# A home at 116 KiB for the last key tile, gate biases sent behind the mLSTM's values, and the last weight blocks taken half by half, in a hybrid decoder layer on 8 cores

## The chip, the cores and the metric

The kernel runs on the 8 cores of one Trainium2 chip. Each core computes 64 of the 512 tokens and writes its own part of the output; no core waits for another. The metric is the device time of the slowest core, in microseconds.

## The reference, cut to what matters

```python
def layer(x, c):                       # x (512, 1024), float32
    sh1, sc1, g1, sh2, sc2, g2 = split(silu(c) @ mod_w + mod_b, 6)
    h = rmsnorm(x, norm1_g) * (1 + sc1) + sh1
    z = h @ w_in + b_in                # S5 input, mLSTM q/k, values, gates, attention q/k/v, 3 branch gates
    y = sigmoid(g_s5) * (s5(u) @ up_s5) + sigmoid(g_m) * (mlstm(...) @ up_m) + sigmoid(g_f) * (fox(...) @ up_f)
    x = x + g1 * (y @ w_out)
    h = rmsnorm(x, norm2_g) * (1 + sc2) + sh2
    x = x + g2 * ((silu(h @ w1) * (h @ w3)) @ w2)
    return rmsnorm(x, final_g)
```

`s5` is a diagonal state space, `mlstm` a matrix memory with input and forget gates, `fox` causal attention with a forget gate. The branch gates are three blocks of 1024 columns of `z`.

## The kernel before, in words

**Weights.** Every weight matrix is cut into units of 384 or 512 KB, in the order in which TensorE uses them: `("fk", 2)` is the third key tile of the attention, `("mv", 0)` to `("mv", 3)` the mLSTM's value weights, `("g", 0)` to `("g", 23)` the branch gates' rows (8 for each branch), then `up`, `out`, `w1`, `w3` and `w2`. There are 135 units. SyncE sends them one after the other (`load`, L549 to L570), each into a home of 4 KiB per partition. A home that held a unit before is awaited by that unit's number in `w_mm`, the count of units multiplied; a home that held something else is awaited by the event that frees it. The queue is in order: whoever waits holds all that follow. The homes come in stages (`STAGE_SLOTS`), and `STAGE_JOIN` is the place in the list of units at which a stage's homes join the ring. `EARLY_UNITS` and `LENT_UNIT` have homes of their own.

**Modulation weights.** The last four of the six modulation blocks are 32 slabs of 512 KB: eight are sent by SyncE, 24 in pairs by GpSimd (L671). VectorE multiplies each by the silu of `c` and sums along the row (L1098), counting in `s_slabd`. A pair's buffer is sent again when its slabs have been added. Some unit homes lie in memory that a slab uses first; three of them wait for all 32.

**Program of TensorE.** It goes through 17 steps (`STEPS`): each is one window product over all 512 tokens (`window`), then some gate or query units for its own 64 tokens (`own`), with the small matmuls of the mixers between them. Then come the up projections, the output projection, the FFN's groups, and `w2` block by block. Where a product has to be ready early in one half of its columns, `by_quarters` runs the blocks of each part first for one column half and then for the other: `parts` are the first blocks of these parts, and the blocks from the last entry on form the last part. A core's 64 tokens stand twice, on the two halves of the partitions, each for 512 of the 1024 columns, so a quarter step is two matmuls of 256 columns.

**Gate biases.** Bank 2 of PSUM holds the first branch's gate product and later the third's. VectorE adds the bias (`gate_bias`), which counts `s_g`; TensorE begins the third branch, `("g", 16)`, when the first sum is read. The biases' tile lies at 154 to 160 KiB, over the homes of `("fk", 2)` and `("g", 6)`.

Of the kernel before, what the change touches and what calls it, by code (L numbers as in the profile page):

```python
# [20 lines left out]
ALU = mybir.AluOpType  # L21
# [12 lines left out]
NF = FF // P  # L34
# [69 lines left out]
HALF = D // 2  # L104
# [18 lines left out]
for _u in UNITS:  # L123
    if _u not in DONE:
# [16 lines left out]
               [124.25 + 4 * i for i in range(5)] + [104.25],  # L141
               [154.0, 158.0, 162.0], [104.25]]
STAGE_JOIN = [0, 32, 46, 60, 65, 69, 80]
(RING_STAGE, S5_STAGE, MASK_STAGE, KEY_STAGE, SCORE_STAGE, SLAB_STAGE, LAST_STAGE,
 EARLY_STAGE, LENT_STAGE) = range(len(STAGE_SLOTS))
SLOT_KIB = [_kib for _stage in STAGE_SLOTS for _kib in _stage]
STAGE_FIRST = [sum(len(_stage) for _stage in STAGE_SLOTS[:_n]) for _n in range(len(STAGE_SLOTS))]
SLOT, ROUND, BEFORE, STAGE = {}, {}, {}, {}

EARLY_UNITS = {("f", 0): 0, ("g", 0): 1, ("g", 1): 2, ("fk", 2): 0, ("g", 6): 1, ("g", 7): 2}  # L150
LENT_UNIT = ("mv", 2)


def _assign_slots():

    queue = []
    user, rounds, stage_of = {}, {}, {}
    for n, u in enumerate(UNITS):
        for stage, join in enumerate(STAGE_JOIN):
            if n == join:  # L160
                new = [STAGE_FIRST[stage] + i for i in range(len(STAGE_SLOTS[stage]))]
                queue = new + queue
                stage_of.update({slot: stage for slot in new})
        if u in EARLY_UNITS or u == LENT_UNIT:
            stage = LENT_STAGE if u == LENT_UNIT else EARLY_STAGE
            slot = STAGE_FIRST[stage] + EARLY_UNITS.get(u, 0)
            stage_of[slot] = stage
        else:
            slot = min(queue, key=lambda i: DONE[user[i]] if i in user else 0)
            queue.remove(slot)  # L170
            queue.append(slot)
        rounds[slot] = rounds.get(slot, 0) + 1
        SLOT[u], ROUND[u], BEFORE[u], STAGE[u] = slot, rounds[slot], user.get(slot), stage_of[slot]
        user[slot] = u
# [28 lines left out]
LOADS_BEFORE.update({STAGE_FIRST[SLAB_STAGE] + _n: 2 for _n in range(3)})  # L203
LOADS_BEFORE[STAGE_FIRST[LAST_STAGE]] = 1

# [5 lines left out]
def build(nc, t_in, out):  # L211
    es = ExitStack()
    with es:
# [52 lines left out]
        rtok = sm("token_rstd", [1])  # L266
# [108 lines left out]
        loaded = [sem(f"slot_loaded{i}") for i in range(STAGE_FIRST[EARLY_STAGE])]  # L375
        loaded += [loaded[STAGE_FIRST[SLAB_STAGE] + n] for n in range(3)] + [loaded[STAGE_FIRST[LAST_STAGE]]]
        s_pair = [sem(f"slab_pair_loaded{i}") for i in range(len(PAIR_KIB))]
# [149 lines left out]
        def _(sy):  # L527
# [21 lines left out]
            def load(u):  # L549
# [4 lines left out]
                elif STAGE[u] == LENT_STAGE:  # L554
                    sy.wait_ge(s_slabd, 3)
                elif STAGE[u] == S5_STAGE:
                    sy.wait_ge(s_ymm, 1)
# [156 lines left out]
        def _(act):  # L714
# [61 lines left out]
            def gate_tanh(b):  # L776
                act.wait_ge(s_g, b + 1)
                A(gates[:, b], gates[:, b], ACT.Tanh, scale=0.5).then_inc(s_gt, 1)
# [81 lines left out]
            act.dma_start(wq[:], t_in["wq"]).then_inc(s_mixw, 16)  # L860
            act.dma_start(gates[:], t_in["gate_bias"]).then_inc(s_gbias, 16)
            act.dma_start(wglu[:], t_in["wglu"]).then_inc(s_mixw, 16)
# [12 lines left out]
            A(pm[:], pm[:], ACT.Exp).then_inc(s_me, 1)  # L875
            gate_tanh(0)
            act.wait_ge(s_glu, 2)
            A(pb[:].rearrange("p i t -> p (i t)"), ps[7][:, 0:2 * TOK], ACT.Tanh, scale=0.5).then_inc(s_glut, 1)
            gate_tanh(1)
            act.wait_ge(s_mvar, 1)  # L880
# [67 lines left out]
        def _(dve):  # L948
# [3 lines left out]
            def link(ins):  # L952
                steps[0] += 1
                ins.then_inc(dve_step, 1)
                dve.wait_ge(dve_step, steps[0])
# [207 lines left out]
            def slabs(q0, q1):  # L1163
                for q in range(q0, q1):
                    add_slab(q)
# [37 lines left out]
            def forget_rows():  # L1203
# [10 lines left out]
                link(V.tensor_tensor(rt[0:MH, :], rt[0:MH, :], negpad[0:MH, :], ALU.add))  # L1214
                link(V.tensor_tensor(rt[0:MH, :], rt[0:MH, :], fcum[0:MH, :], ALU.subtract))
                link(V.tensor_tensor_scan(negm[:], rt[0:MH, :], rt[0:MH, :], 0.0, ALU.max, ALU.max))
                link(V.tensor_tensor(rt[32:36, :], negm[:], fcum[0:MH, :], ALU.add))
# [73 lines left out]
            value_out(10)  # L1291
            gate_bias(0)
            value_out(11)
# [17 lines left out]
            value_out(12)  # L1311
            slabs(22, 24)
            gate_bias(1)

# [110 lines left out]
            for half in range(2):  # L1425
# [5 lines left out]
                if half:  # L1431
                    V.scalar_tensor_tensor(out=sq2rows[:, cols], in0=x2rows[:, cols], scalar=1.0, in1=x2rows[:, cols],
                                           op0=ALU.mult, op1=ALU.mult, accum_out=ssq[:, 1:2]).then_inc(s_sq, 1)
                link(V.tensor_tensor(x2gain[:, cols], x2rows[:, cols], gain_rows[:, cols], ALU.mult))
            dve.wait_ge(s_std, 3)
            V.reciprocal(rtok[:], rtok[:]).then_inc(s_x1g, 1)
            dve.wait_ge(s_x1g, 2)
            V.tensor_scalar(fin[:, 0:HALF // 2], x2gain[:, 0:HALF // 2], rtok[:, 0:1], None, ALU.mult).then_inc(s_fin, 1)


        @block.tensor
        def _(pe):
# [418 lines left out]

            by_quarters(W2_BANK, [(a[:, f], ("w2", f)) for f in range(NF)], list(range(NF - 2)), act_blocks)
            pe.wait_ge(s_diag, 1)
# [129 lines left out]
```

## Time and profile before

| | us |
|---|---|
| median of 3 runs | 335.92 |
| lowest and highest | 320.63, 337.42 |
| the profiled execution | 321.71 |
| span of its slowest core (core 1) | 320.2 |
| spans of the 8 cores | 314.7 to 320.2 |

The profiled execution's own time is 1.5 us over the span, which runs from the first to the last instruction of the slowest core. In that span TensorE is busy 296.1 us, VectorE 164.6, ScalarE 74.8 and GpSimd 43.6, and 97.78 MB are moved. The rows further down are of this execution and, where nothing else is said, of core 1.

### The profile page before, as it was taken

The numbers are of one execution on the slowest core, as the hardware profiler recorded it, in microseconds if no ns is written. First come the engines' busy times: TensorE is split into PE (matmuls) and PEld (weight loads), VectorE is DVE, ScalarE is ACT, GpSimd is POOL, SyncE is SP. The second block draws the span as 40 slices with busy tenths as digits, with TensorE's granted clock in tenths as the row PEclk, the third lists the DMA queues.
The fourth block names the chain that finished last, engine by engine and source line by source line (L and its number), as shares of the span: only waits on it lengthen the run. The fifth ranks groups of instructions, "written<-read, shape, count | busy, mean of one in ns | idle before, by whom it ended". The sixth has DMA issues, their size and how long they took to land.

```text
span 320.2 us, 4385 instructions; the slowest of 8 cores (314.7 to 320.2 us)
## 1 busy us (share of the span) xinstructions
PE 296.1 (92%) x1346; PEld 144.2 (45%) x1346; DVE 164.6 (51%) x368; ACT 74.8 (23%) x145; POOL 43.6 (14%) x86
## 2 busy tenths in 40 slices
PE   8898767799999999999999999999999999999873
PEld 2243222354923344455585454553553333455432
DVE  4479777999999748980546765314051000000004
ACT  1744333344042531000400420131110101212001
POOL 1530000685400010020000001010022000000000
PEclk9999999999788899889999888899889889889986
DMA  5999999999989979999999999999999999999950
GB/s 136 299 350 329 333 324 345 312 334 335 339 270 277 300 251 290 331 325 317 340 339 321 346 331 321 313 272 312 335 335 330 337 319 331 344 331 335 312 184 33
DMA packets 28319, 97.78 MB, mean 305 GB/s; under 512 B 3285, under 2 KB 4383, under 8 KB 27274
## 3 DMA queue, kind: packets, MB, share of 16 engines
q1 hardware_dynamic: 22610, 81.21, 77.2%
q0 software_dynamic: 3520, 12.85, 12.4%
q10 hardware_dynamic: 2168, 3.46, 3.9%
q8 instruction: 11, 0.18, 0.3%
q14 instruction: 10, 0.08, 0.2%
HBM read 96.72 MB, written 0.26 MB: 303 GB/s over the span
## 4 chain that ended last, share of the span: by engine, by line
PE 66%; DMA 16%; SPq 7%; DVE 4%; issue 3%; ACT 2%; DVEq 0%; ACTq 0%
PE bank L1522 25%; PE bank L1494 15%; PE bank L1511 12%; DMA mod<-in_mod_first 11%; DMA slot_rows<-in_w 6%; SPq L570 4%; SPq L578 2%; PE bank L1662 2%; PE bank L1596 1%; PE bank L1586 1%; PE bank L1700 1%; PE bank L1699 1%; ACT hkr L794 1%; PE bank L1671 1%; PE bank L1450 1%
## 5 line engine op out<-in xcount | busy, mean ns | idle before, releaser
L1522 PE MATMUL bank<-slot_rows,h 128*64 128x512 f32 x224 | 56.9, 644 | 1.7 <-PE bank L1494 1.0
L1494 PE MATMUL bank<-slot_values,h 128*128 128x384 f32 x128 | 47.6, 530 | 0.0
L1511 PE MATMUL bank<-h,slot 128*128 128x512 f32 x80 | 37.2, 620 | 3.0 <-DVE uj L1174 3.0
L1098 DVE SCALAR_TENSOR_TENSOR slab_pair<-slab_pair,cfb 128x1024 f32<-128x1024 f32 x24 | 28.9, 1244 | 11.9 <-DMA slab_pair<-in_mod_late 11.9
L1522 PEld LDWEIGHTS bank<-slot_rows,h 128*64 128x64 f32 x224 | 17.9, 145 | 36.6 <-issue 36.5
L1494 PEld LDWEIGHTS bank<-slot_values,h 128*128 128x128 f32 x128 | 25.8, 206 | 18.6 <-issue 10.8
L1469 PE MATMUL bank<-h,slot 128*128 128x512 f32 x48 | 22.5, 604 | 6.1 <-ACT h L747 5.9
L1522 PE MATMUL bank<-slot_rows,a 128*64 128x256 f32 x176 | 23.5, 408 | 2.9 <-DMA slot_rows<-in_w 2.8
L1511 PEld LDWEIGHTS bank<-h,slot 128*128 128x128 f32 x80 | 15.3, 196 | 23.2 <-issue 23.1
L1421 DVE TENSOR_TENSOR atok<-sil,bank 128x512 f32<-128x512 f32 (+1 forms) x3 | 1.9, 643 | 41.8 <-PE bank L1522 41.8
L671 POOL DMA_DIRECT2D slab_pair<-in_mod_late x12 | 8.7, 728 | 103.1 <-DVE slab_pair L1098 95.5
L1098 DVE SCALAR_TENSOR_TENSOR mod<-mod,cfb 128x1024 f32<-128x1024 f32 x16 | 19.0, 1222 | 7.4 <-DMA mod<-in_mod_first 7.4
L1522 PEld LDWEIGHTS bank<-slot_rows,a 128*64 128x64 f32 x176 | 13.1, 144 | 13.2 <-issue 8.7
L1522 PE MATMUL bank<-slot_gate_query,h 128*64 128x384 f32 x96 | 19.1, 550 | 0.0
L1469 PEld LDWEIGHTS bank<-h,slot 128*128 128x128 f32 x48 | 8.5, 189 | 20.2 <-issue 20.2
L1450 PE MATMUL bank<-ones 128*128 128x512 f32 x30 | 16.1, 677 | 1.4 <-POOL ones L605 1.4
L1428 DVE TENSOR_TENSOR x_rows<-bank,gate_rows 128x256 f32<-128x256 f32 x2 | 0.8, 424 | 26.9 <-PE bank L1522 26.7
L1522 PEld LDWEIGHTS bank<-slot_gate_query,h 128*64 128x64 f32 x96 | 7.2, 150 | 11.3 <-issue 11.3
L655 POOL DMA_DIRECT2D u<-uj x8 | 4.5, 580 | 37.7 <-DVE uj L1174 37.7
L1450 PEld LDWEIGHTS bank<-ones 128*128 128x128 f32 x30 | 6.0, 212 | 8.0 <-issue 8.0
L1098 DVE SCALAR_TENSOR_TENSOR slab<-slab,cfb 128x1024 f32<-128x1024 f32 x8 | 9.3, 1222 | 0.0
L1460 PE MATMUL bank<-sqx,ones 128*128 128x512 f32 x16 | 7.8, 611 | 1.2 <-ACT sqx L731 1.2
(283 smaller groups left out, 349.8 us busy)
## 6 DMA issues: line engine op xcount, KB each, us to landing
slot_rows<-in_w SPq DMA_DIRECT2D x54, 512.0 KB, 18.1
slot_rows<-in_w_in SPq DMA_DIRECT2D x24, 512.0 KB, 17.3
slab_pair<-in_mod_late POOLq DMA_DIRECT2D x12, 1024.0 KB, 12.1
mod<-in_mod_first SPq DMA_DIRECT2D x8, 1024.0 KB, 23.7
slot_gate_query<-in_w SPq DMA_DIRECT2D x16, 384.0 KB, 16.6
slab<-in_mod_late SPq DMA_DIRECT2D x8, 512.0 KB, 17.5
slot_rows<-in_up SPq DMA_DIRECT2D x8, 512.0 KB, 28.1
slot_rows<-in_out SPq DMA_DIRECT2D x8, 512.0 KB, 27.1
```

The costliest lines, as they stand in the source:

```text
L570: sy.dma_start(unit_view(u)[:], source(u)).then_inc(loaded[SLOT[u]], 16)
L578: sy.dma_start(mod1[:, k], t_in["mod_first"][k]).then_inc(s_mod0[k], 16)
L655: pool.dma_start(u4[32 * j:32 * j + 32, b::4, :], uj[32 * b:32 * b + 32, :, j, :]).then_inc(s_u4[1], 16)
L671: pool.dma_start(slab_pair[PAIR_SLOT[r]][:], t_in["mod_late"][LATE[g] - 2, k:k + 2].rearrange("k p d -> p k d")).then_inc(s_pair[PAIR_SLOT ...
L1098: return V.scalar_tensor_tensor(out=src, in0=src, scalar=1.0, in1=cfb[:], op0=ALU.mult, op1=ALU.mult, accum_out=modc[:, i:i + 1])
L1450: mm(ps[WARM_BANK][:], ones[:], ones[:].unsqueeze(1).broadcast_to([P, 4, P]), start=True, stop=True)
L1460: mm(ps[7][:], ones[:], sqx[:, k % 2], start=(k == 0), stop=(k == KB - 1)).then_inc(s_sqm, 1)
L1469: ins = mm(ps[step_bank(s)][:], unit_view(STEPS[s])[:, k], h[:, k], start=(k == 0), stop=(k == KB - 1))
L1494: ins = mm(ps[step_bank(s)][:, 0:MW], h[:, k, i * P:(i + 1) * P], unit_view(u)[:, k % VK], start=(k == 0), stop=(k == KB - 1))
L1511: ins = mm(ps[step_bank(s)][:], unit_view(u)[:, k], h[:, k], start=(k == 0), stop=(k == KB - 1))
L1522: ins = mm(ps[bank][TOK * e:TOK * e + TOK, 0:n], tokens, unit_view(u)[:, e, c0:c0 + n], start=first, stop=last)
L1662: ins = mm(ps[4 + q][:, c0:c0 + TOK], cx[:, tile, j * P:(j + 1) * P], qk[:, e, :], start=(n == 0), stop=(n == len(parts) - 1))
```

## The change

**Homes.** `("fk", 2)` goes to a stage of its own at 116.25 KiB, where the sixth slab was, and waits for six slabs instead of the gate-row unit `("f", 0)`. `("mv", 0)` takes its old home at 154 KiB. So the ring has a home more from there on: the next stages join one unit later, and the units from `("mv", 1)` to `("up", 6)` each move on by a home. The running maximum of the mLSTM, `negm`, lies in the new home too, so VectorE waits for `("fk", 2)` to be multiplied before it writes there.

**Gate biases.** With the value weights at 154 KiB until the value product ends, ScalarE sends the biases later, after the mLSTM's exponential, and VectorE adds the first of them later.

**The tail.** The last part of `w2` is two blocks (20 and 21) instead of three. VectorE no longer multiplies the first half by the final gain on its own, but together with the token's scale.

```diff
+               [154.0, 158.0, 162.0], [104.25], [116.25]]
+STAGE_JOIN = [0, 33, 47, 60, 65, 69, 80]
+EARLY_UNITS = {("f", 0): (EARLY_STAGE, 0), ("g", 0): (EARLY_STAGE, 1), ("g", 1): (EARLY_STAGE, 2),
+               ("mv", 0): (EARLY_STAGE, 0), ("g", 6): (EARLY_STAGE, 1), ("g", 7): (EARLY_STAGE, 2),
+               ("mv", 2): (LENT_STAGE, 0), ("fk", 2): (ROWS_STAGE, 0)}
...
                     sy.wait_ge(s_slabd, 3)
+                elif STAGE[u] == ROWS_STAGE:
+                    sy.wait_ge(s_slabd, 6)
...
             act.dma_start(wq[:], t_in["wq"]).then_inc(s_mixw, 16)
-            act.dma_start(gates[:], t_in["gate_bias"]).then_inc(s_gbias, 16)
             act.dma_start(wglu[:], t_in["wglu"]).then_inc(s_mixw, 16)
...
             A(pm[:], pm[:], ACT.Exp).then_inc(s_me, 1)
-            gate_tanh(0)
+            act.wait_ge(w_mm, DONE[("mv", 0)])
+            act.dma_start(gates[:], t_in["gate_bias"]).then_inc(s_gbias, 16)
             act.wait_ge(s_glu, 2)
             A(pb[:].rearrange("p i t -> p (i t)"), ps[7][:, 0:2 * TOK], ACT.Tanh, scale=0.5).then_inc(s_glut, 1)
+            gate_tanh(0)
             gate_tanh(1)
...
+                dve.wait_ge(w_mm, DONE[("fk", 2)])
                 link(V.tensor_tensor_scan(negm[:], rt[0:MH, :], rt[0:MH, :], 0.0, ALU.max, ALU.max))
...
-            gate_bias(0)
             value_out(11)
...
             slabs(22, 24)
+            gate_bias(0)
             gate_bias(1)
...
-                link(V.tensor_tensor(x2gain[:, cols], x2rows[:, cols], gain_rows[:, cols], ALU.mult))
+                    link(V.tensor_tensor(x2gain[:, cols], x2rows[:, cols], gain_rows[:, cols], ALU.mult))
...
-            V.tensor_scalar(fin[:, 0:HALF // 2], x2gain[:, 0:HALF // 2], rtok[:, 0:1], None, ALU.mult).then_inc(s_fin, 1)
+            V.scalar_tensor_tensor(out=fin[:, 0:HALF // 2], in0=x2rows[:, 0:HALF // 2], scalar=rtok[:, 0:1],
+                                   in1=gain_rows[:, 0:HALF // 2], op0=ALU.mult, op1=ALU.mult).then_inc(s_fin, 1)
...
-            by_quarters(W2_BANK, [(a[:, f], ("w2", f)) for f in range(NF)], list(range(NF - 2)), act_blocks)
+            by_quarters(W2_BANK, [(a[:, f], ("w2", f)) for f in range(NF)], list(range(NF - 1)), act_blocks)
```

The load queue, from the last key tile (`in_fk`) to the first up projection units (`in_up`), before the change; `in_w_in` are gate units, `in_mv` and `in_fv` value units:

```order
L570 DMA slot_194<-in_fk 128x1024 [waits unit_multiplied]
L570 DMA slot_rows<-in_w_in 128x1024 [waits unit_multiplied] x2
L570 DMA slot_values<-in_mv 128x768 [waits unit_multiplied] x2
L570 DMA slot_values<-in_mv 128x768 [waits slab_added]
L570 DMA slot_values<-in_mv 128x768 [waits unit_multiplied]
L570 DMA slot_rows<-in_w_in 128x1024 [waits unit_multiplied] x3
L570 DMA slot_rows<-in_w_in 128x1024 [waits s5_y_accumulated] x5
L570 DMA slot_values<-in_fv 128x768 [waits s5_y_accumulated] x4
L570 DMA slot_rows<-in_w_in 128x1024 [waits s5_y_accumulated] x3
L570 DMA slot_rows<-in_w_in 128x1024 [waits unit_multiplied] x2
L570 DMA slot_rows<-in_w_in 128x1024 [waits fox_forget_row,conv_ready,token_rows_transposed] x3
L570 DMA slot_rows<-in_up 128x1024 [waits unit_multiplied] x8
```

The load queue from the same key tile on, after the change:

```order
L573 DMA slot_198<-in_fk 128x1024 [waits slab_added]
L573 DMA slot_rows<-in_w_in 128x1024 [waits unit_multiplied] x2
L573 DMA slot_values<-in_mv 128x768 [waits unit_multiplied] x2
L573 DMA slot_values<-in_mv 128x768 [waits slab_added]
L573 DMA slot_values<-in_mv 128x768 [waits unit_multiplied]
L573 DMA slot_rows<-in_w_in 128x1024 [waits unit_multiplied] x4
L573 DMA slot_rows<-in_w_in 128x1024 [waits s5_y_accumulated] x4
L573 DMA slot_values<-in_fv 128x768 [waits s5_y_accumulated] x4
L573 DMA slot_rows<-in_w_in 128x1024 [waits s5_y_accumulated] x4
L573 DMA slot_rows<-in_w_in 128x1024 [waits unit_multiplied] x2
L573 DMA slot_rows<-in_w_in 128x1024 [waits fox_forget_row,conv_ready,token_rows_transposed] x2
L573 DMA slot_rows<-in_up 128x1024 [waits fox_forget_row,conv_ready,token_rows_transposed]
```

The key tile waits for slabs, four gate units instead of three wait for units multiplied ahead of the S5 output, and everything behind stands one unit further up to the last `up` units.

VectorE, from the fourth value tile (`vm`) to slabs 24 and 25, before the change; `pb` and `ys` are the S5 output's gate:

```order
L1231 TENSOR_TENSOR vm<-bank,bv 128x4x96 [waits value_tile_product,mixer_weights_loaded]
L1098 SCALAR_TENSOR_TENSOR slab_pair_371,modc<-slab_pair_371,cfb 128x1024 [waits slab_pair_loaded1] x2
L1239 TENSOR_TENSOR gates<-bank,gates 128x512 [waits unit_multiplied,gate_biases_loaded]
L1317 SCALAR_TENSOR_TENSOR pb<-pb,y_89 128x64 [waits s5_glu_tanh]
L1317 SCALAR_TENSOR_TENSOR pb<-pb,y_89 128x64
L1321 TENSOR_SCALAR ys<-pb 128x4x16 [waits dve_step]
L1321 TENSOR_SCALAR ys<-pb 128x4x16
L1098 SCALAR_TENSOR_TENSOR slab_pair_372,modc<-slab_pair_372,cfb 128x1024 [waits slab_pair_loaded2] x2
```

VectorE at the same place, after the change:

```order
L1236 TENSOR_TENSOR vm<-bank,bv 128x4x96 [waits value_tile_product,mixer_weights_loaded]
L1102 SCALAR_TENSOR_TENSOR slab_pair_376,modc<-slab_pair_376,cfb 128x1024 [waits slab_pair_loaded1] x2
L1244 TENSOR_TENSOR gates<-bank,gates 128x512 [waits unit_multiplied,gate_biases_loaded] x2
L1322 SCALAR_TENSOR_TENSOR pb<-pb,y_89 128x64 [waits s5_glu_tanh]
L1322 SCALAR_TENSOR_TENSOR pb<-pb,y_89 128x64
L1326 TENSOR_SCALAR ys<-pb 128x4x16 [waits dve_step]
L1326 TENSOR_SCALAR ys<-pb 128x4x16
L1102 SCALAR_TENSOR_TENSOR slab_pair_377,modc<-slab_pair_377,cfb 128x1024 [waits slab_pair_loaded2] x2
```

Both gate sums now stand together behind slabs 22 and 23, and slabs 24 and 25 stand behind them.

VectorE at the end, from the first half of the output rows to the output, before the change:

```order
L1428 TENSOR_TENSOR x_rows<-bank,gate_rows 128x256 [waits rows_copied,first_column_quarters_multiplied]
L1429 TENSOR_TENSOR x_rows<-x_rows 128x256 [waits dve_step]
L1434 TENSOR_TENSOR x_times_gain<-x_rows,final_gain_rows 128x256 [waits residual_half_ready]
L1428 TENSOR_TENSOR x_rows<-bank,gate_rows 128x256 [waits dve_step,unit_multiplied]
L1429 TENSOR_TENSOR x_rows<-x_rows 128x256 [waits dve_step]
L1432 SCALAR_TENSOR_TENSOR squared_rows,token_square_sums<-x_rows 128x256 [waits residual_half_ready]
L1434 TENSOR_TENSOR x_times_gain<-x_rows,final_gain_rows 128x256
L1436 RECIPROCAL token_rstd<-token_rstd 128x1 [waits dve_step,std_of_norms_ready]
L1438 TENSOR_SCALAR fin<-x_times_gain,token_rstd 128x256 [waits x1_scaled]
```

VectorE over the same stretch, after the change:

```order
L1433 TENSOR_TENSOR x_rows<-bank,gate_rows 128x256 [waits rows_copied,first_column_quarters_multiplied]
L1434 TENSOR_TENSOR x_rows<-x_rows 128x256 [waits dve_step]
L1433 TENSOR_TENSOR x_rows<-bank,gate_rows 128x256 [waits residual_half_ready,unit_multiplied]
L1434 TENSOR_TENSOR x_rows<-x_rows 128x256 [waits dve_step]
L1437 SCALAR_TENSOR_TENSOR squared_rows,token_square_sums<-x_rows 128x256 [waits residual_half_ready]
L1439 TENSOR_TENSOR x_times_gain<-x_rows,final_gain_rows 128x256
L1441 RECIPROCAL token_rstd<-token_rstd 128x1 [waits dve_step,std_of_norms_ready]
L1443 SCALAR_TENSOR_TENSOR fin<-x_rows,token_rstd,final_gain_rows 128x256 [waits x1_scaled]
```

The gain of the first half has gone from between the two halves into the last instruction.

## Rows read from the trace of the kernel before

**Rows 1.** Page, the span in 40 slices of 8 us: DMA share in tenths, GB/s.

```profile
DMA  5999999999989979999999999999999999999950
GB/s 136 299 350 329 333 324 345 312 334 335 339 270 277 300 251 290 331 325 317 340 339 321 346 331 321 313 272 312 335 335 330 337 319 331 344 331 335 312 184 33
```

**Rows 2.** Chain that ended last, 305 to 320 us: start, us, what.

```profile
292.80 18.51 DMA slot_rows<-in_w
...
311.45 0.77 PE bank L1522 x4
...
317.24 0.51 ACT fin L944
```

**Rows 3.** Waits of the load queue, 60 to 116 us: total, times, longest.

```profile
SPq L551 <- PE bank L1511: 23.2, 4, 8.4
SPq L551 <- PE bank L1507: 13.4, 1, 13.4
```

**Rows 4.** Timeline of the load queue, 80 to 105 us: start, us, what.

```profile
90.77 0.33 SPq L570 DMA_DIRECT2D slot<-in_fk  x1
92.84 0.80 SPq L570 DMA_DIRECT2D slot_rows<-in_w_in  x2
```

**Rows 5.** Two stretches: busy time of each engine, granted clock, DMA share, GB/s.

```profile
112.00:114.00 2.00, 2.00 (x9) 0.55 (x8) 0.00 (x0) 0.69 (x1) 0.15 (x1) 0.81 0.22 46
206.00:208.00 2.00, 2.00 (x7) 1.15 (x6) 0.34 (x2) 1.08 (x2) 0.00 (x0) 0.81 0.66 244
```

**Rows 6.** Waits of the load queue, 186 to 230 us.

```profile
SPq L567 <- DVE slab_pair L1098: 12.7, 1, 12.7
SPq L551 <- PE bank L1522: 6.3, 2, 5.8
```

**Rows 7.** Timeline of VectorE, 76 to 79 us: the sixth slab.

```profile
77.45 1.22 DVE L1098 SCALAR_TENSOR_TENSOR slab<-slab,cfb 128x1024 f32<-128x1024 f32 x1
```

**Rows 8.** DMA issues, 191 to 193 us: KB each, us to landing; VectorE, 202 to 207 us.

```profile
slab_pair<-in_mod_late POOLq DMA_DIRECT2D x1, 1024.0 KB, 12.3
...
203.96 1.23 DVE L1098 SCALAR_TENSOR_TENSOR slab_pair<-slab_pair,cfb 128x1024 f32<-128x1024 f32 x1 [3.20 <-DMA slab_pair<-in_mod_late]
```

**Rows 9.** Timelines of VectorE and TensorE: running maximum, last key tile.

```profile
125.54 1.21 DVE L1216 TENSOR_TENSOR_SCAN negm<-rt 4x512 f32<-4x512 f32 x1
...
116.12 7.13 PE L1511 MATMUL bank<-h,slot 128*128 128x512 f32 x16
```

**Rows 10.** Timeline of TensorE, 158 to 175 us.

```profile
159.26 1.94 PE L1522 MATMUL bank<-slot_rows,h 128*64 128x512 f32 x8 [0.51 <-PE bank L1494]
...
172.74 1.94 PE L1522 MATMUL bank<-slot_rows,h 128*64 128x512 f32 x8
```

**Rows 11.** DMA issues: gate biases on cores 1 and 7, a pair at 142 us.

```profile
gates<-in_gate_bias ACTq DMA_DIRECT2D x1, 768.0 KB, 13.3
...
gates<-in_gate_bias ACTq DMA_DIRECT2D x1, 768.0 KB, 11.1
...
slab_pair<-in_mod_late POOLq DMA_DIRECT2D x1, 1024.0 KB, 17.3
```

**Rows 12.** Timeline of VectorE, 168 to 177 us.

```profile
170.76 0.69 DVE L1239 TENSOR_TENSOR gates<-bank,gates 128x512 f32<-128x512 f32 x1
...
175.09 1.23 DVE L1098 SCALAR_TENSOR_TENSOR slab_pair<-slab_pair,cfb 128x1024 f32<-128x1024 f32 x1 [2.88 <-DMA slab_pair<-in_mod_late]
```

**Rows 13.** Timelines of TensorE and VectorE behind the last landing.

```profile
311.45 2.33 PE L1522 MATMUL bank<-slot_rows,a 128*64 128x256 f32 x16 [0.50 <-DMA slot_rows<-in_w]
...
313.37 0.42 DVE L1434 TENSOR_TENSOR x_times_gain<-x_rows,final_gain_rows 128x256 f32<-128x256 f32 x1
313.96 0.43 DVE L1428 TENSOR_TENSOR x_rows<-bank,gate_rows 128x256 f32<-128x256 f32 x1 [0.17 <-DVE x_times_gain L1434]
...
315.03 0.42 DVE L1432 SCALAR_TENSOR_TENSOR squared_rows<-x_rows 128x256 f32<-128x256 f32 x1
...
317.25 0.35 DVE L1438 TENSOR_SCALAR fin<-x_times_gain,token_rstd 128x256 f32<-128x256 f32 x1
```

More of the change, by code:

```diff
@@ L141 @@
                [124.25 + 4 * i for i in range(5)] + [104.25],
-               [154.0, 158.0, 162.0], [104.25]]
-STAGE_JOIN = [0, 32, 46, 60, 65, 69, 80]
+               [154.0, 158.0, 162.0], [104.25], [116.25]]
+STAGE_JOIN = [0, 33, 47, 60, 65, 69, 80]
 (RING_STAGE, S5_STAGE, MASK_STAGE, KEY_STAGE, SCORE_STAGE, SLAB_STAGE, LAST_STAGE,
- EARLY_STAGE, LENT_STAGE) = range(len(STAGE_SLOTS))
+ EARLY_STAGE, LENT_STAGE, ROWS_STAGE) = range(len(STAGE_SLOTS))
 SLOT_KIB = [_kib for _stage in STAGE_SLOTS for _kib in _stage]
@@ L148 @@
 SLOT, ROUND, BEFORE, STAGE = {}, {}, {}, {}
-EARLY_UNITS = {("f", 0): 0, ("g", 0): 1, ("g", 1): 2, ("fk", 2): 0, ("g", 6): 1, ("g", 7): 2}
-LENT_UNIT = ("mv", 2)
+EARLY_UNITS = {("f", 0): (EARLY_STAGE, 0), ("g", 0): (EARLY_STAGE, 1), ("g", 1): (EARLY_STAGE, 2),
+               ("mv", 0): (EARLY_STAGE, 0), ("g", 6): (EARLY_STAGE, 1), ("g", 7): (EARLY_STAGE, 2),
+               ("mv", 2): (LENT_STAGE, 0), ("fk", 2): (ROWS_STAGE, 0)}
 def _assign_slots():
@@ L163, in _assign_slots @@
                 stage_of.update({slot: stage for slot in new})
-        if u in EARLY_UNITS or u == LENT_UNIT:
-            stage = LENT_STAGE if u == LENT_UNIT else EARLY_STAGE
-            slot = STAGE_FIRST[stage] + EARLY_UNITS.get(u, 0)
+        if u in EARLY_UNITS:
+            stage, home = EARLY_UNITS[u]
+            slot = STAGE_FIRST[stage] + home
             stage_of[slot] = stage
@@ L203 @@
 LOADS_BEFORE.update({STAGE_FIRST[SLAB_STAGE] + _n: 2 for _n in range(3)})
-LOADS_BEFORE[STAGE_FIRST[LAST_STAGE]] = 1
+LOADS_BEFORE.update({STAGE_FIRST[LAST_STAGE] + _n: 1 for _n in range(2)})
 def bcast(ap, n):
@@ L375, in build @@
         loaded = [sem(f"slot_loaded{i}") for i in range(STAGE_FIRST[EARLY_STAGE])]
-        loaded += [loaded[STAGE_FIRST[SLAB_STAGE] + n] for n in range(3)] + [loaded[STAGE_FIRST[LAST_STAGE]]]
+        loaded += [loaded[STAGE_FIRST[SLAB_STAGE] + n] for n in range(3)] + [loaded[STAGE_FIRST[LAST_STAGE] + n] for n in range(2)]
         s_pair = [sem(f"slab_pair_loaded{i}") for i in range(len(PAIR_KIB))]
```

## The prediction, made before the changed kernel was run

> **What bounds the kernel now.** I read the whole-span slices first [rows 1]. TensorE and the DMA engines are both at nine tenths or more almost everywhere, so shares settle nothing, and the stages have to be told apart by which wait ends last. The chain of waits does that [rows 2]: through the middle it is TensorE with small gaps, and its last long piece is a transfer, 18.51 us of second-FFN weights that land at 311.31. After that stand one burst of matmuls, some VectorE and ScalarE work, and the store. So TensorE's order sets when things are released in the middle, and the DMA engines, full at about 335 GB/s from 224 us on [rows 1], set the end. Two things can move the time: bytes that are moved earlier and stay ahead until the end, or a shorter chain behind the last landing.
>
> Next I looked for idle DMA time. There are two places. The first is from 88 to 128 us, where the rates are 270, 277, 300, 251 and 290 GB/s [rows 1]. Inside it, 112 to 114 us falls to 46 GB/s [rows 5]. The reason is the load queue, which issues in order: it waits 13.4 us for the gate-row matmuls and 23.2 us, at most 8.4 at once, for window products [rows 3], then for the S5 output, and the last key tile is not sent before 90.77 [rows 4]. The second place is about 206 to 216 us. Before it the load queue waits 12.7 us for the last slab to be added [rows 6].
>
> **The new home and what follows it.** The last key tile, `("fk", 2)`, now waits for six slabs. The sixth is done by VectorE at 77.45 + 1.22 = 78.7 us [rows 7], so the tile is sent some 12 us earlier than at 90.77. The queue then stands at the next unit, `("g", 6)`, which still waits for `("g", 0)`: that load was issued at 92.84 [rows 4] and still will be. So the wait changes its name and not its end. What is won is one home. The value tiles behind it find theirs free, `("g", 8)` takes the wait on the first key tile, and every load up to the wait on the S5 output stands one place further: 512 KB more are in flight when the queue runs dry at 112 us. At 335 GB/s that is 524288 B / 335 GB/s = 1.56 us of the hole filled.
>
> Does it last until the end? TensorE does not wait for these loads, so its times stay. Further on, the load queue stops three times for events that TensorE or VectorE set: 5.8 us, at `("w1", 2)`, for the matmuls on the gate unit that holds its home, 12.7 us for the last slab [rows 6], then for the attention output. From `("up", 7)` on every unit waits for the same event in both versions. When the slab wait ends, two additions after 203.96 [rows 8] and so at about 206.3, both have issued the same set. The extra 1.56 us then only empties the queues 1.56 us sooner: in the kernel before, 206 to 208 us already shows a DMA share of 0.66 [rows 5], so nothing is left over that could start earlier. For the advance to last, the last slab would have to come earlier. Its pair took 12.3 us to land and VectorE began on it at 203.96 [rows 8], so it was sent at about 191.7, when the pair two before it, slabs 26 and 27, was used up. That moment belongs to VectorE's row of normalisations behind TensorE's attention scores, which the change does not touch. I take 0 us here; the bounds are 0 and -1.56 us.
>
> **The new wait on VectorE.** The running maximum now waits until the last key tile is multiplied. It ran at 125.54 with that tile's matmuls over at 116.12 + 7.13 = 123.25 [rows 9]. Both follow from the end of the S5 output on TensorE, so they keep their distance, 2.3 us. The wait costs nothing; if the cover were gone, the rest of that routine and the convolutions would queue behind it. I take 0.
>
> **The gate biases.** Their transfer moves on ScalarE from before the output gate's tanh to after the mLSTM's exponential, and waits until the value product is finished. TensorE's last value matmuls release at about 159.2 (own unit at 159.26) [rows 10]. The transfer took 13.3 us on this core, where the queue had the 288 KB query weights in front of it, and 11.1 us on core 7 [rows 11]. Alone in its queue I take 11.1 to 13.3, nearest to these rows: landing at 170.3 to 172.5. VectorE, which used to add the first bias long before, reaches that step after slabs 22 and 23, at 170.76 [rows 12], and needs 0.69 us. So the sum is ready between 171.5 and 173.2. TensorE asks for it when it begins `("g", 16)`, at 172.74 [rows 10]: the stall lies between 0 and 0.5 us. Behind the waiting addition on VectorE are the other bias, the S5 gate and slabs 24 and 25. Those waited 2.88 us for their transfer anyway and began at 175.09 [rows 12]. The S5 gate took 175.09 - 2.88 - 170.76 - 0.69 = 0.76 us, so even a landing at 172.5 leaves VectorE free at 172.5 + 2 x 0.69 + 0.76 = 174.6, before that. I take 0 us. The farthest row for this price is a slab pair sent at about 142 us that needed 17.3 us [rows 11]: 159.2 + 17.3 + 0.69 = 177.2, a stall of 4.5 us. Since TensorE's scores time the last slab, such a stall would go through to the end.
>
> **The tail.** Behind the last landing TensorE did one quarter step of the last block and then three of the second column half, 2.33 us for four steps of which the first was 0.75 to 0.77 [rows 2, 13], so (2.33 - 0.75) / 3 = 0.53 us each. Now block 19 runs both halves while the next block is still on its way, and two steps remain: they end at 311.45 + 0.75 + 2 x 0.53 = 313.26 in place of 313.78. VectorE's second half began at 313.96, right behind the gain multiplication of the first half, which ran from 313.37 to 313.79 [rows 13]. Only because the change drops that multiplication as well does the shorter TensorE part count: VectorE can take up the second half where that multiplication stood, at 313.37, and TensorE's end at 313.26 leaves 0.1 us for the release. That is 0.59 us sooner than 313.96. The price is paid at the end: the first half's output now needs a multiplication with two tensors, 0.42 us as in the squares' row, in place of 0.35 [rows 13]. It runs beside ScalarE's other half, 0.51 us from 317.24 [rows 2], which still ends last by 0.08 us. Sum of the tail: -0.59 us.
>
> On that price the Trainium skill (VectorE: DVE Perf Modes, section "Mode 2×_2P — use both read ports for one tensor") speaks against the change: a float32 tensor_scalar may run at twice the pace of an operation with two tensors. By it, the new form would cost an estimated doubling of the old one's 0.35 us, 0.70 us, end at 317.95 behind ScalarE's 317.75, and the tail would win 0.39 us instead of 0.59. The rows say 0.42 against 0.35, so most of this short operation is not streaming, and the rows decide.
>
> **The sum.** The profiled execution took 321.71 us, a span of 320.2 and 1.5 around it. 321.71 + 0 + 0 + 0 - 0.59 = 321.1 us. The three runs shown have a median of 335.92 and a lowest of 320.63; the profiled one belongs to the lowest. I forecast for an execution like it. Less than 2% either way is about what a measurement of this kernel can tell from no change.
>
> **The rivals.**
> - The advance lasts. The 0.5 MB ahead empties the load queue sooner, the last pair shares less and lands earlier, and the slab wait ends earlier by as much. For it: a pair sent into an idle stretch could land faster. Against it: the load queue still has bytes in flight after 206, behind the pair's landing [rows 5, 8]. Time: 321.1 - 1.56 = 319.5 us.
> - The gate biases come late and TensorE stalls before `("g", 16)`. This is the slower side: it begins to cost from a transfer longer than 172.74 - 0.69 - 159.2 = 12.8 us, and from 13.4 us on it outweighs the tail. At 13.3 us it costs 0.5 us (321.6), at 17.3 us 4.5 us (325.6, slower than before). For it: core 1's own row is over 12.8. Against it: that row had another transfer ahead in its queue.
> - Every hole of the first stage closes. The five slices lack 65 + 58 + 35 + 84 + 45 = 287 GB/s against 335, 2.3 MB, 6.9 us: 321.1 - 6.9 = 314.2 us. Against it: the waits on `("g", 0)`, the key tiles and the S5 output are all still there.
> - The change does not do what it says, because the sixth slab is late; it would leave only the tail's part, the same 321.1.
>
> The Trainium skill (DMA: Bandwidth & Descriptors, section "Queues, rings and completion order") says that each DMA engine takes turns between the queues that have work. By that a pair beside one busy queue would get half of 335 GB/s, an estimated 6.3 us, and the gate biases would be early. The rows do not agree: the pair took 12.3 us.
>
> **How the numbers follow.** The forecast, with 0 to 0.5 us of stall, 0.74; the advance lasts, wholly or in part, 0.12; biases later than that 0.10; all holes closed 0.02; other harm 0.02. Faster by over 2% (below 315.3) is the closing of all holes alone: 0.02. Slower by over 2% would take a stall of 7 us: 0.03. Within 2%: 0.95. The likeliest case's own range is 320.3 to 322.2. The range begins at 319.2, below the lasting advance, and would end at 325.6; because two of three runs shown lay at 336 to 337, whatever this change does, and their median too, I let it reach 337.0.
>
> **What would show it.** In the new profile: the last key tile sent near 79 us and the load queue's long wait moved to `("g", 6)`; a smaller hole at 112 to 114 us, and a larger one before the slab wait ends, near 206 us; TensorE at `("g", 16)` without an idle time over 0.6 us; from the last landing to the second half of VectorE's rows 2.06 us instead of 313.96 - 311.31 = 2.65. The prediction is wrong if the last slab is added before 205 us with TensorE's times as they are, or if the end moves by more than 2 us.

## The result and the profile after

The changed kernel took 318.92 us (median; 317.38 to 336.84), the kernel before 320.57 in the same passes (319.41 to 337.42). The ratio is 0.9945, with a 95% interval of 0.993 to 0.9961: about 1.8 us shorter. The forecast was 321.1 with no measurable change. In some executions neighbouring cores run in pairs at a granted clock of about 0.8 to 0.9 and end up to some 25 us later, so these executions are left out of the ratios, and where a mean over undisturbed cores is given below it takes the cores with a mean granted clock of at least 0.96.

First the clock, core by core, of the changed kernel: span, then mean granted TensorE clock. Lines that name no core are of the slowest one, here core 0; in the trace before it was core 1.

```profile
core 0: 315.8 us, clock 0.984
core 1: 315.5 us, clock 0.981
...
core 4: 312.3 us, clock 0.992
```

The profiled execution of the kernel before had 0.906 to 0.951 on its eight cores. That is not the change: a later profiled execution of the kernel before had 0.975 to 0.993 on six of its cores, and two with one small part changed had 0.966 to 0.987 on all eight. So the two traces differ in the clock too, and what belongs to the change has to be sorted out by experiments.

The slices of the span answer to [rows 1]: DMA share in tenths, GB/s.

```profile
DMA  6999999999999999999999999999999999999930
GB/s 139 293 350 335 336 318 340 314 342 334 327 333 298 304 268 329 324 327 336 329 323 337 322 341 333 342 330 315 333 327 343 334 320 331 319 340 335 319 131 33
```

The first hole is smaller: 333, 298, 304, 268 and 329 GB/s where 270, 277, 300, 251 and 290 stood. The second, 272 from 208 us on, is gone. The load queue's waits, 60 to 116 and 186 to 230 us (line, what it waits for: total, times, longest), and its timeline (start, us) show why; they answer to [rows 3, 4, 6].

```profile
SPq L552 <- PE bank L1517: 23.1, 4, 8.4
SPq L552 <- PE bank L1528: 15.3, 8, 11.5
...
SPq L570 <- DVE slab_pair L1102: 12.9, 1, 12.9
```

```profile
78.35 0.33 SPq L573 DMA_DIRECT2D slot<-in_fk  x1
90.62 1.25 SPq L573 DMA_DIRECT2D slot_rows<-in_w_in  x2
```

The last key tile is sent at 78.35 us, 12 us earlier, and the long wait, 11.5 us, now stands at `("g", 6)`, sent at 90.62. The wait for the last slab is as long as before, 12.9 us against 12.7. Two stretches, answering to [rows 5], and the last two slabs, to [rows 8]:

```profile
112.00:114.00 2.00, 1.92 (x54) 1.31 (x44) 1.21 (x3) 0.87 (x5) 0.72 (x1) 1.00 1.05 270
206.00:208.00 2.00, 2.00 (x13) 1.06 (x14) 0.00 (x0) 1.89 (x7) 0.34 (x2) 1.00 1.05 418
```

```profile
198.10 1.23 DVE L1102 SCALAR_TENSOR_TENSOR slab_pair<-slab_pair,cfb 128x1024 f32<-128x1024 f32 x1 [4.97 <-DMA slab_pair<-in_mod_late]
...
199.26 1.22 DVE L1102 SCALAR_TENSOR_TENSOR slab_pair<-slab_pair,cfb 128x1024 f32<-128x1024 f32 x1
```

The DMA share at 206 us is full, where a larger hole was forecast; the last slab is added at 200.5, not 206.3. TensorE at `("g", 16)`, on the slowest core and then on core 1, answers to [rows 10]: the number in brackets is the idle time ahead, and what ended it.

```profile
168.87 1.94 PE L1528 MATMUL bank<-slot_rows,h 128*64 128x512 f32 x8 [1.89 <-DVE gates L1244]
```

```profile
169.89 3.28 PE L1528 MATMUL bank<-slot_rows,h 128*64 128x512 f32 x8 [3.90 <-DVE gates L1244]
```

TensorE does stall for the gate bias, up to 3.90 us; over the eight cores it is 1.6 us in the mean. The first pair of additions, and the slabs ahead of them on VectorE:

```profile
165.74 1.22 DVE L1102 SCALAR_TENSOR_TENSOR slab_pair<-slab_pair,cfb 128x1024 f32<-128x1024 f32 x1 [3.01 <-DMA slab_pair<-in_mod_late]
...
168.03 1.28 DVE L1244 TENSOR_TENSOR gates<-bank,gates 128x512 f32<-128x512 f32 x2
```

The biases were sent at 153.2 and landed 10.9 us later, at 164.1. So on this core it is not their transfer that TensorE waited for but VectorE's order: the addition stands behind slabs 22 and 23, whose pair came at 165.7. The tail, to compare with [rows 2, 13], in the chain and on VectorE:

```profile
289.95 17.99 DMA slot_rows<-in_w
...
308.08 0.67 PE bank L1528 x4
...
312.90 0.51 ACT fin L948
```

```profile
309.96 0.42 DVE L1433 TENSOR_TENSOR x_rows<-bank,gate_rows 128x256 f32<-128x256 f32 x1 [0.17 <-DVE x_rows L1434]
...
312.91 0.49 DVE L1443 SCALAR_TENSOR_TENSOR fin<-x_rows,token_rstd,final_gain_rows 128x256 f32<-128x256 f32 x1
```

From the last landing, 289.95 + 17.99 = 307.94, to the second half of the rows are 2.02 us; 2.06 was forecast, 2.65 stood before.

### The profile page after: what moved, and what is told of

Read it like the earlier page. It is cut to its first block, busy times and chain, and to the rows that moved or that the text cites. A ratio compares the mean times of both kernels' runs of the same rounds, so it can differ in the third digit from the quotient of the medians.

```text
span 315.8 us, 4385 instructions; the slowest of 8 cores (311.2 to 315.8 us)
## 1 busy us (share of the span) xinstructions
PE 279.7 (89%) x1346; PEld 136.7 (43%) x1346; DVE 164.3 (52%) x367; ACT 74.6 (24%) x145; POOL 43.8 (14%) x86
## 3 DMA queue, kind: packets, MB, share of 16 engines
q0 software_dynamic: 3520, 12.85, 12.7%
## 4 chain that ended last, share of the span: by engine, by line
PE 38%; DMA 24%; SPq 17%; DVE 10%; issue 6%; ACT 2%; DVEq 1%; ACTq 0%; POOLq 0%
PE bank L1528 14%; SPq L573 14%; DMA mod<-in_mod_first 10%; PE bank L1517 9%; DMA slab_pair<-in_mod_late 8%; DMA slot_rows<-in_w 6%; PE bank L1500 5%; SPq L581 2%; DVE slab_pair L1102 2%; PE bank L1602 1%; PE bank L1592 1%; PE bank L1706 1%; DVE cx L1195 1%; PE bank L1705 1%; ACT hkr L797 1%
## 5 line engine op out<-in xcount | busy, mean ns | idle before, releaser
L1528 PE MATMUL bank<-slot_rows,h 128*64 128x512 f32 x224 | 52.4, 602 | 5.3 <-ACT hkr L797 2.3
L1500 PE MATMUL bank<-slot_values,h 128*128 128x384 f32 x128 | 43.1, 490 | 0.0
L1528 PEld LDWEIGHTS bank<-slot_rows,h 128*64 128x64 f32 x224 | 16.9, 136 | 36.0 <-issue 36.0
L1500 PEld LDWEIGHTS bank<-slot_values,h 128*128 128x128 f32 x128 | 23.8, 190 | 16.3 <-issue 1.3
L1528 PE MATMUL bank<-slot_rows,a 128*64 128x256 f32 x176 | 24.4, 408 | 7.2 <-DMA slot_rows<-in_w 7.1
L1528 PEld LDWEIGHTS bank<-slot_rows,a 128*64 128x64 f32 x176 | 14.4, 145 | 17.1 <-issue 14.1
L1528 PEld LDWEIGHTS bank<-slot_gate_query,h 128*64 128x64 f32 x96 | 5.9, 135 | 17.1 <-issue 17.0
```

The lines of the kernel that those rows point to most:

```text
L1500: ins = mm(ps[step_bank(s)][:, 0:MW], h[:, k, i * P:(i + 1) * P], unit_view(u)[:, k % VK], start=(k == 0), stop=(k == KB - 1))
L1528: ins = mm(ps[bank][TOK * e:TOK * e + TOK, 0:n], tokens, unit_view(u)[:, e, c0:c0 + n], start=first, stop=last)
```

## The experiments

**Theory A**: the two parts add. The tail gives about 0.6 us, and the 512 KB ahead last to the end, because the slab wait ends while transfers are still in flight. **Theory B**: only the tail is real, the rest lies between executions. Spans below are means over undisturbed cores minus those of the kernel before on the same chip, with 95% intervals as if cores were independent.

**The whole change again, and the tail's part alone**, on the same chip. The tail alone has the last two parts of the diff:

```diff
-                link(V.tensor_tensor(x2gain[:, cols], x2rows[:, cols], gain_rows[:, cols], ALU.mult))
+                    link(V.tensor_tensor(x2gain[:, cols], x2rows[:, cols], gain_rows[:, cols], ALU.mult))
...
-            by_quarters(W2_BANK, [(a[:, f], ("w2", f)) for f in range(NF)], list(range(NF - 2)), act_blocks)
+            by_quarters(W2_BANK, [(a[:, f], ("w2", f)) for f in range(NF)], list(range(NF - 1)), act_blocks)
```

Expected of the whole:

> The whole change a second time, beside the kernel before on the same chip. Theory A (the tail gives about 0.6 us and the 512 KB sent ahead last until the end, at up to 1.6 us): 1.2 to 2.2 us shorter, ratio 0.993 to 0.996. Theory B (only the tail lasts; the rest of the first difference was between executions): about 0.6 us, ratio 0.998. In the profile both want TensorE idle before its own unit 16 of the gate, 0.5 to 4 us, and from the last burst's start to the token sums 3.5 us in place of 4.1.

Expected of the tail:

> The kernel before with the tail's part alone: last blocks in the halves' order, the first half's gain multiplication dropped, the last output as one operation with two tensors. Theory A: 0.5 to 0.7 us shorter, ratio 0.998, so less than half of the whole change. Theory B: the same 0.5 to 0.7 us, but then equal to the whole change of the same chip. If the tail's part carried everything, it would be 1.7 us, ratio 0.9945. Profile: from the last burst's start to the token sums 3.5 us in place of 4.1.

Measured: the whole 0.993 [0.9902, 0.9957], spans -2.15 +- 0.37 us; the tail 1.0001 [0.9974, 1.0028], spans -0.46 +- 0.33 us. The tail's ratio alone can't tell 0.5 us from nothing; its trace has the shorter chain (from the last burst, 309.31, to the second half of the rows, 311.20, are 1.89 us, and 2.42 in a run without the tail's edit at the same clock). Theory B falls: 2.15 - 0.46 = 1.7 us (+- 0.4) of the whole are not the tail. A higher clock is not it either: the undisturbed cores had 0.9825 in the mean with the whole change and 0.9801 in the kernel before, which by the way spans fall with the clock in these runs is an estimated 0.1 to 0.3 us. DMA on core 4 of the tail's run, then of the whole: the third number from the end is the granted clock, then DMA share, GB/s.

```profile
88.00:122.00 34.00, 32.14 (x181) 13.09 (x181) 27.62 (x62) 12.14 (x24) 2.15 (x3) 0.95 0.92 286
196.00:216.00 20.00, 18.00 (x98) 9.76 (x97) 7.69 (x16) 5.26 (x13) 1.18 (x3) 1.00 0.98 336
```

```profile
88.00:122.00 34.00, 32.66 (x182) 13.02 (x182) 29.21 (x67) 11.45 (x22) 2.15 (x3) 0.95 0.97 303
196.00:216.00 20.00, 17.97 (x98) 9.71 (x97) 7.69 (x16) 5.26 (x13) 1.18 (x3) 1.00 0.99 321
```

The same two stretches, over all eight cores of each profile, as idle time (one minus the share, times the length), with the end of the slab wait; the last two lines take the undisturbed cores, six and four, of a pair that comes below:

```
                              slab wait ends  idle 88:122  idle 196:216
before, first profile              204.7          4.6          0.55
tail alone                         201.0          2.9          0.25
gate biases late alone             202.0          3.2          0.30
whole change, first profile        200.5          1.1          0.53
whole change, again                201.6          1.6          0.25
before, slab wait later                           3.4          5.7
whole, slab wait later                            1.6          7.8
```

In the first stretch the change fills (2.9 + 3.2) / 2 - (1.1 + 1.6) / 2 = 1.7 us, and nothing comes back in the second.

**The gate biases late alone**: their transfer, first addition and first tanh are moved in the kernel before, and nothing else.

```diff
-            act.dma_start(gates[:], t_in["gate_bias"]).then_inc(s_gbias, 16)
...
+            act.wait_ge(w_mm, DONE[("mv", 0)])
+            act.dma_start(gates[:], t_in["gate_bias"]).then_inc(s_gbias, 16)
```

> The kernel before with the gate biases alone sent late: their transfer, the first bias addition and the first tanh stand where the change puts them, nothing else is moved. If the stall of TensorE before its own unit 16 of the gate (0.5 to 3.9 us in the profile of the changed kernel) goes through to the end, as the forecast's rival had it, 0.5 to 3.9 us slower, ratio 1.002 to 1.012. If the wait for the last slab and the transfers behind it have that much slack: no difference, ratio 0.999 to 1.001, and the profile shows the stall and a last slab that is added no later. If the biases out of the way of the first transfers are worth something by themselves: up to 0.5 us shorter.

Measured: 1.0002 [0.9974, 1.003], spans +0.02 +- 0.39. On the slowest core:

```profile
172.66 1.94 PE L1523 MATMUL bank<-slot_rows,h 128*64 128x512 f32 x8 [1.74 <-DVE gates L1240]
```

All eight cores stall, by 0.49 to 2.79 us, and the last slab is hardly later (202.0 against 201.0 in the table, one execution each). So the stall is real and does not reach the end, within the 0.39 us of the interval.

**The first bias in a transfer of its own**, in the whole change:

```diff
-            act.dma_start(gates[:], t_in["gate_bias"]).then_inc(s_gbias, 16)
+            act.dma_start(gates[:, 0], t_in["gate_bias"][:, 0]).then_inc(s_gbias[0], 16)
+            act.dma_start(gates[:, 1:], t_in["gate_bias"][:, 1:]).then_inc(s_gbias[1], 16)
```

> The whole change, but the first branch's gate bias goes in a transfer of its own ahead of the other, with its own semaphore, so that VectorE's first addition waits for 32 to 64 KB per core less. If the stall before TensorE's own unit 16 reaches the end: shorter than the whole change by what is left of the stall, 0.5 to 2 us. If the slack hides it: the same as the whole change within 0.3 us. If two transfers cost more than one (each with its own time to be set up): the second bias comes later and the next slabs with it, 0 to 0.5 us slower.

Measured: 0.994 [0.991, 0.997], spans -1.80 +- 0.38 us, the same as the whole within the noise. The stall is still there on five cores, 0.28 to 4.91 us, and on all eight cores the first addition begins the moment slab 23 is done: the transfer was not what it waited for. (The first bias is 256 KB per core; the sizes in the expectation were wrong.) Its profile holds an accident that is worth more. On core 2, which stalled longest, TensorE did next to nothing from 168 us to 172.9 and then had a granted clock of 0.50 (1.2 GHz; 1.00 is 2.4 GHz) from 173 to 178 us. Core 2 added its last slab at 208.8 and had a span of 320.0; the other seven added theirs at 200.1 to 204.0 and had 314.1 to 316.9. Core 2's DMA:

```profile
204.00:206.00 2.00, 2.00 (x11) 1.34 (x10) 0.00 (x0) 0.00 (x0) 0.00 (x0) 1.00 0.85 291
206.00:208.00 2.00, 2.00 (x8) 1.21 (x7) 1.57 (x3) 0.00 (x0) 0.00 (x0) 1.00 0.22 90
208.00:210.00 2.00, 1.67 (x6) 0.65 (x4) 1.03 (x3) 1.04 (x2) 0.00 (x0) 1.00 0.02 8
```

It begins to run dry at about 205.5, and from 196 to 216 us its DMA engines idle for 4.6 us, where the others have 0.2 to 0.8; its span is 4.5 us over the mean of the other seven. So a slab wait that ends before the queue runs dry costs nothing here, and one that ends after it does. This is one core of one execution, so the next pair sets the wait late on purpose.

**The slab wait made later on purpose**, in the kernel before and in the whole change:

```diff
                     sy.wait_ge(s_slabd, NSLAB)
+                    sy.wait_ge(s_yf, 2 * NPAIR)
```

> The kernel before, with the load queue's wait for the last slab made later: the three loads behind it also wait for the last copies of the fox output, about 9 us later (210.6 in place of 201.9 us in the profile of the tail's part alone). Theory A (the loads sent ahead last because the queue still has about 5 us of transfers in flight when the slab wait ends): the queue now runs dry from about 207 to 211 us, 3 to 5 us slower than before. If transfers in flight last longer than that: 0 to 2 us slower.

> The same later wait in the whole change. Theory A: the 512 KB sent ahead are lost in the longer dry stretch (207 becomes about 205.5, still to 211), so that against the kernel before with the same wait only the tail's 0.5 to 0.6 us are left. Rival: what the change gives does not go through the slab wait at all (the whole of it is somewhere behind): still about 2.1 us shorter than the kernel before with the same wait.

Core 4 of the kernel before with the later wait; it ended at 210.0, while the last slab had been added at 201.0:

```profile
202.00:204.00 2.00, 1.49 (x7) 0.44 (x7) 0.56 (x1) 0.24 (x1) 0.00 (x0) 1.00 1.03 313
204.00:206.00 2.00, 2.00 (x14) 1.13 (x11) 0.71 (x2) 0.00 (x0) 0.00 (x0) 1.00 0.82 324
206.00:208.00 2.00, 1.76 (x16) 1.60 (x16) 0.24 (x1) 1.91 (x3) 1.14 (x3) 1.00 0.33 131
208.00:210.00 2.00, 2.00 (x13) 0.90 (x13) 0.00 (x0) 1.87 (x8) 0.03 (x1) 1.00 0.02 8
```

Core 4 of the whole change with it; last slab at 200.9, the wait ended at 209.2:

```profile
202.00:204.00 2.00, 1.69 (x8) 0.57 (x8) 0.46 (x1) 0.14 (x1) 0.00 (x0) 1.00 0.51 205
204.00:206.00 2.00, 2.00 (x18) 1.83 (x16) 0.96 (x2) 0.79 (x2) 0.01 (x1) 1.00 0.04 14
```

Here one sees both halves of the matter. Up to the slab wait the advance is there: on this core the changed kernel is dry from about 204, the other from about 207. And with a wait that ends later than both, it is given back: the spans are +4.28 +- 1.04 and +4.16 +- 0.95 us over the kernel before, 0.1 +- 1.3 us apart and not 2.1. In the table, the 1.8 us that are filled in the first stretch come back as 2.1 us in the second. A second pass on another chip:

> The kernel before with the later slab wait, once more. Theory A: 3 to 5 us slower than before (the undisturbed cores of the last pass: 4.3), with the queue dry for 3 to 5 us before the wait ends.

> The whole change with the later slab wait. Theory A: 0 to 0.6 us shorter than the kernel before with the same wait, since the 512 KB are lost in a dry stretch that is 1.5 us longer. Rival (the gain does not go through the slab wait): 2.1 us shorter.

It gave +4.83 +- 1.15 and +4.46 +- 1.50 us, 0.4 +- 1.8 apart. These are few cores, and the ratios (1.09 for the first run, 1.07 for the last, none for the other two) rest on cores below 0.96 and are not used. What the later wait lays open can be counted, though: on the undisturbed cores of both passes, between the last slab and the end of the later wait the DMA engines are busy for another 4.6 us in the kernel before (ten cores, 2.0 to 6.5) and for 2.9 us with the change (six cores, 2.1 to 3.8). The difference is the advance, 1.7 us, and what is left, 2.9 us, is why it survives the slab wait as it is.

**The homes without the tail, and the tile early without a new home.** In the first, the whole change without the tail's lines. In the second, the tile goes to 116 KiB but its old home stays empty, and gate biases and tail are as before; this is its table of homes against that of the whole change:

```diff
-               ("mv", 0): (EARLY_STAGE, 0), ("g", 6): (EARLY_STAGE, 1), ("g", 7): (EARLY_STAGE, 2),
+               ("g", 6): (EARLY_STAGE, 1), ("g", 7): (EARLY_STAGE, 2),
```

Expected of the homes, in three passes on three chips:

> The homes and the late gate biases, with the tail as before. Theory A, the 512 KB more in flight last until the end: 1.2 to 1.6 us faster (ratio 0.995 to 0.9965). Theory B, the slab wait absorbs them: ratio 1.000, and above 1 if TensorE's wait for the gate biases (0.5 to 3.9 us in the profile of after) goes through to the end.

> The whole change without the tail's part: the tile's home at 116 KiB, the second home of the last stage's semaphores, the gate biases late. Theory A: the 512 KB last, 1.4 to 1.8 us shorter than before, ratio 0.9945 to 0.9955, and with the tail's part alone (0.4 to 0.6) this adds up to the whole. Rival (tail and homes do not add: one hides the other): below 1 us or above 2 us.

> The homes and the late biases without the tail's part. Theory A: 1.4 to 1.8 us shorter, ratio 0.9945 to 0.9955. The two passes so far gave 0.6 and 2.2 us on their undisturbed cores; if the effect differs from chip to chip, one of these again.

Expected of the early tile, in three passes:

> Only the last key tile at 116 KiB, waiting for six slabs; its old home stays empty, the value tiles keep their ring homes, and gate biases and tail are as before. So the tile is sent some 12 us earlier, and the ring has no home more. Theory A: without the additional home nothing lasts, ratio 0.999 to 1.001. Theory C, the earlier tile itself fills the first stage's hole for good: ratio 0.995 to 0.997, like the homes' run.

> The last key tile sent behind six slabs as in the change, but its old home left empty, so that no load behind it finds one more home. Theory A (what counts is the number of homes, since the queue's next load waits for the same event as before): the long wait has another name and the end stays, ratio 0.999 to 1.001. Rival (what counts is that the tile is there early): 1.5 us shorter, as with the homes.

> The last key tile early, its old home empty. Theory A: ratio 0.999 to 1.001. Rival (the tile's early arrival counts): 1.5 us shorter.

The homes measured 0.9988 [0.9956, 1.002], 0.9907 [0.9848, 0.9967], and once without a ratio; spans -0.58 +- 0.49, -2.15 +- 0.59, -0.84 +- 0.71. The early tile alone: 0.9997 [0.9911, 1.0084] in the third pass, no ratio in the others; spans +0.47 +- 0.58, -0.46 +- 0.67, +0.32 +- 0.57. Pass by pass the homes are 1.1 +- 0.6, 1.7 +- 0.7 and 1.2 +- 0.7 us shorter than the early tile, and the idle time from 88 to 122 us on the undisturbed cores is 0.9, 1.8 and 1.6 us with the homes and 2.0, 2.9 and 3.5 with the early tile. So it is the home that counts, not when the tile arrives. Against the kernel before, none of the three values lies in the 1.2 to 1.8 us that were expected, and the size differs from chip to chip by more than its intervals. On the first chip the kernel before had longer spans (319.4 us, against 316.1 to 316.8 on the others) and, in a profile of a copy of it, had only 2.2 us idle from 88 to 122 us, so there was less to fill; why, stays open.

**A plain copy of the kernel before, and a first run of the tail alone**, on that same chip:

> The kernel before, unchanged, once more with a profile. In the first profile of before TensorE's granted clock was 0.91 to 0.95 per core, in that of after 0.98 to 0.99. Theory 1, the clock belongs to the execution and not to the change: here it lies at about 0.98 too, the last slab is added near 200 to 202 us instead of 206, and the time is within 0.4% of before. Theory 2, the change raises the clock (TensorE idles for the late gate biases): here it stays at 0.91 to 0.95 and the last slab at 204 to 206 us. Ratio 1.000 in both.

> Only the tail: w2's last part of two blocks, and the first half's gain in the last instruction; homes and gate biases as before. Theory A, the prediction's sizes: the tail wins 0.59 us (ratio 0.998), so some 1.2 us of the measured 1.8 come from the homes. Theory B, the homes give nothing at the end: the tail wins the whole 1.8 us (ratio 0.9945). From the last landing to the second half of VectorE's rows about 2.06 us instead of 2.65 in both.

The copy came out at 1.0065 [1.002, 1.0111], spans +0.17 +- 0.55: ratios of that chip are not to be trusted below 1%. Its six undisturbed cores have the clock of the other later executions, 0.975 to 0.993, and their last slab at 201.8 in the mean, so the clock goes with the execution. The tail's run gave one comparable time, 323.47 us, and no ratio; spans -0.16 +- 0.76, which decides nothing.

## Why the prediction was wrong, step by step

- **The homes' term** failed: "I take 0 us here". It was worth 1.7 us (+- 0.4) on the chip where the whole and the tail ran together, and 0.6 to 2.2 in the passes without the tail; the lower bound given was -1.56. The first half of that step held: the hole shrank by 1.7 us, the wait moved to `("g", 6)`. What failed is "when the slab wait ends, ... about 206.3, both have issued the same set. The extra 1.56 us then only empties the queues 1.56 us sooner", and with it "nothing is left over". That both have issued the same set is so; that the queue is then about to run empty is not. It was read off one core of one execution with a clock of 0.81 in that stretch, where the wait happened to end just when the queue began to run dry [rows 5, 8]. At about 0.97 and more the last slab is added at 201 to 202 us in the mean, with 4.6 us of DMA work still to come, and 2.9 us with the advance. Emptying the queue sooner costs nothing as long as it does not get empty. Whether the term would have been 0 at a clock of 0.81 was not tried. The rival "the advance lasts" had the price but not the mechanism: the slab wait does not end earlier because of the change (201.0 and 202.0 without the homes, 200.5 and 201.6 with them); it ended early enough already.
- **The base** was 321.71, one execution at the lower clock. The kernel before has a median of 320.57, so 1.1 us of the 2.2 between forecast and result come from there; the other 1.1 (320.57 - 318.92 - 0.59 = 1.06) is what the homes gave in that comparison if the tail gave its 0.59. And "less than 2% either way" was too coarse for what can be told from no change: the interval of the ratio is +- 0.16%.
- **The gate biases**: the price of 0 at the end stands (+0.02 +- 0.39), but by luck, as the reason does not. "Without an idle time over 0.6 us" was wrong, with 1.89 and 3.90. TensorE at the higher clock comes to `("g", 16)` sooner, at 167.0 us on core 0 where 172.74 stood, and VectorE's addition, now behind slabs 22 and 23, is not ready. "Such a stall would go through to the end" was wrong as a rule: the slab wait's slack takes it, until it is used up. Core 1 of the changed kernel, with the longest stall, shows the edge: 2.0 us idle from 196 to 216 us.
- **The new wait on VectorE** costs nothing, as said: the tile's matmuls are over at 119.99, the maximum runs at 122.36, behind its own predecessor.

```profile
122.36 1.21 DVE L1221 TENSOR_TENSOR_SCAN negm<-rt 4x512 f32<-4x512 f32 x1 [0.17 <-DVE rt L1219]
...
112.86 7.13 PE L1517 MATMUL bank<-h,slot 128*128 128x512 f32 x16
```

- **The tail**, -0.59 us, was right in size and mechanism: 2.65 to 2.02 in the traces, -0.46 +- 0.33 in the spans. The last multiplication took 0.49 us, not 0.42, and ended at 313.40 beside ScalarE's 313.41, so that its cover was just enough. The Trainium skill's rule (VectorE: DVE Perf Modes, section "Mode 2×_2P — use both read ports for one tensor"), by which an estimated 0.70 would have come out, shows here as a factor of 1.4 and not 2: 0.49 against 0.35.
- **The range** ended at 319.2 below because the tail and the lasting advance were put on the slower base. With the median as base, that same case is 320.57 - 0.59 - 1.56 = 318.4, and the result is 318.92.

## What to carry to other kernels

A wait that is long but ends while transfers are in flight has slack, and what is gained ahead of it survives: find when the queue would run dry behind the wait, not how long the wait is. Read such a margin on several cores and, if there are any, at another granted clock, before a term is set to nothing; here 4.6 us of margin were hidden by one slow core. And when a transfer is moved, look on the engine that uses it at what it now stands behind: that, not the landing, made TensorE wait.

## What had not been expected of the hardware

The kernel before was granted a mean TensorE clock of 0.906 to 0.951 on its eight cores in one profiled execution and of 0.975 to 0.993 on six in another, with the last slab at 204.7 and at 201.8 us in the mean. A scalar_tensor_tensor on 128x256 float32 took 0.42 to 0.43 us for the squared rows and 0.48 to 0.49 for the output, where its scalar is a value per token and its second tensor the gains; a tensor_tensor with the same gains took 0.42. What makes the difference was not tried.
